# Reading the attention caches of a streaming encoder step by whole key rows through one place

### Which function is being tuned?

```python
aq, ak, av, iq, ik, iw, bq, bk, bv, gates = jnp.split(rmsnorm(x, g_attn) @ w_in, splits, axis=-1)
# keys and values: cached rows, then the new ones
ka_all = jnp.concatenate([ca_k, ak], axis=1)   # cache_a_k: (1, 8, 128, 8 heads, 64) float32, 2 MB
va_all = jnp.concatenate([ca_v, av], axis=1)   # cache_a_v, cache_b_k, cache_b_v: the same shape
oa = top-k attention (indexer scores pick the keys)
ob = band attention with a relative bias
merged = sigmoid(ga) * (oa @ w_br_a) + sigmoid(gb) * (ob @ w_br_b)
x = x + merged @ w_out
# PEER: 8 heads, top 16 experts each, 128 experts per token
h = rmsnorm(x, g_ffn)
a = gelu(einsum('nhkd,nd->nhk', u[e], h))
x = x + einsum('nhk,nhkd->nd', g * a, v[e])
```

### What was edited?

The two pairs of places become one place of 4096 values per partition, `cached`, at 2048 to 6144 of the arena. A whole tensor (2 MB) is read into it in four loads of two streams, in pieces of 2 KB (a key's eight heads); keys of a, values of a, keys of b and values of b follow one another. A load waits until the tensor before it is no longer read: values for the last transposes of the keys, keys of b for the last value product of a. The first loads wait for what was in the place before. The transposed keys `kcT` move to 0 to 2048. The sample's branch b scores move two positions later for the first pair (29.5 to 31.5) and one for the last, its softmax from 36.5 to 37, and a few others by half a position. The order of the loads in SyncE's queue changes with it.

```diff
-values_a=[27.5, 28, 28.5, 29.5], heads_b=26.5, score_b=[29.5, 31, 32.5, 33.5], soft_b=36.5,
-values_b=[39, 39.5, 40.5, 41], gates=[34, 35, 38, 41], gate_copy=[37.5, 37.5, 38.5, 41.5],
+values_a=[27.5, 28, 28.5, 29.5], heads_b=26.5, score_b=[31.5, 32.5, 33.5, 34.5], soft_b=37,
+values_b=[39.5, 40, 40.5, 41], gates=[34, 35, 38.5, 41], gate_copy=[38, 38, 39, 41.5],
...
-        raw = part(0, 2048).rearrange("p (s b c) -> p s b c", s=2, b=STREAMS)
-        kcT = part(2048, 2048).rearrange("p (s b c) -> p s b c", s=2, b=STREAMS)
+        kcT = part(0, 2048).rearrange("p (s b c) -> p s b c", s=2, b=STREAMS)
-        vc = part(4096, 2048).rearrange("p (s b c) -> p s b c", s=2, b=STREAMS)
+        cached = part(2048, 4096).rearrange("p (b c) -> p b c", b=STREAMS)
...
-            def cache_load(what, n):
-
-                br, hp = divmod(n, PAIRS)
-                src = i[f"cache_{'ab'[br]}_{what}"][0].rearrange("b k h d -> k b (h d)")[:, :, hp * P:hp * P + P]
-                if n >= 2:
-
-                    b2, hp2 = divmod(n - 2, PAIRS)
-                    if what == "k":
-                        sp.wait_ge(to(C, "transposed"), batch(C, "cache", b2, hp2, 1) + 1)
-                    elif n < 6:
-                        sp.wait_ge(to(C, "pv_done"), b2 * PAIRS + hp2 + 1)
+            def cache_load(n, pairs=range(PAIRS)):
+
+                src = i["cache_" + ("a_k", "a_v", "b_k", "b_v")[n]][0].rearrange("b k h d -> k b (h d)")
+                for m in pairs:
+                    if n == 0:
+                        sp.wait_ge(*[(to(B, "logits_done"), 2), (to(B, "logits_done"), 2), (to(C, "index_done"), 1),
+                                     (to(B, "pv_done"), 2 * PAIRS)][m])
+                    elif n == 2:
+                        sp.wait_ge(to(C, "pv_done"), PAIRS)
                     else:
-                        sp.wait_ge(to(C, "transposed"), batch(C, "cache", 1, hp, 1) + 1)
-                dst = raw if what == "k" or n >= 6 else vc
-                sp.dma_start(dst[:, n % 2], src).then_inc(S(f"{what}cache_in{n % 2}"), 16)
+                        sp.wait_ge(to(C, "transposed"), batch(C, "cache", n // 2, PAIRS - 1, 1) + 1)
+                    sp.dma_start(cached[:, 2 * m:2 * m + 2, :], src[:, 2 * m:2 * m + 2, :]).then_inc(S("cache_in"), 16)
...
-            sp.wait_ge(to(GL, "heads_ready"), 4)
-            cache_load("k", 0)
-            cache_load("k", 1)
+            cache_load(0, [0, 1])
             weights("second", "br_b")
...
+            cache_load(0, [3])
+            weights("second", "out0")
+            weights("second", "out1")
+            cache_load(0, [2])
             weights("second", "pq0")
             weights("second", "pq1")
-            cache_load("k", 4)
-            cache_load("k", 5)
+            cache_load(1)
             weights("second", "pq2")
-            cache_load("v", 2)
-            cache_load("v", 3)
             weights("second", "pq3")
-            cache_load("v", 4)
-            cache_load("v", 5)
-            cache_load("k", 6)
-            weights("sample", "gate0")
-            cache_load("k", 7)
-            for name in ("gate1", "gate2", "gate3"):
+            cache_load(2)
+            for name in ("gate0", "gate1", "gate2"):
                 weights("sample", name)
-                if name == "gate1":
-                    cache_load("v", 6)
-                    cache_load("v", 7)
+            cache_load(3)
+            weights("sample", "gate3")
...
-                        pe.wait_ge(S(f"kcache_in{n % 2}"), 16 * (n // 2 + 1))
+                        pe.wait_ge(S("cache_in"), 64 * (2 * br + 1))
-                            transposes(C, ("cache", br, hp, half), [raw[:, n % 2, b]
+                            transposes(C, ("cache", br, hp, half), [cached[:, b, hp * P:hp * P + P]
...
-                        pe.wait_ge(S(f"vcache_in{n % 2}"), 16 * (n // 2 + 1))
+                        pe.wait_ge(S("cache_in"), 64 * (2 * br + 2))
```

More of the change, by code:

```diff
@@ L831, in steps @@
                             if n == 0:
-                                act.wait_ge(to(B, "logits_done"), 2)
+                                act.wait_ge(to(GL, "heads_ready"), 4)
                             for half in range(2):
@@ L959, in put @@
                     elif t == 0 and first == 4 * TOKENS:
-                        act.wait_ge(to(C, "pair_scored"), 2 * PAIRS)
+                        act.wait_ge(to(C, "pv_done"), 2 * PAIRS)
                     elif t == 0 and first == 12 * TOKENS:
                         act.wait_ge(to(C, "logits_read"), 2)
-                    elif t == 0 and first == 0:
-                        act.wait_ge(to(C, "pv_done"), 2 * PAIRS)
                     elif t == 0 and first == 22 * TOKENS:
@@ L1186, in values @@
                     n = br * PAIRS + hp
-                    cached = vc if n < 6 else raw
                     if L is C:
-                        pe.wait_ge(S(f"vcache_in{n % 2}"), 16 * (n // 2 + 1))
+                        pe.wait_ge(S("cache_in"), 64 * (2 * br + 2))
                     for odd in range(2):
@@ L1205, in values @@
                             p0 = odd * 2 * P + b * NEW
-                            ins = pe.matmul(out, cached[:, n % 2, b, HD * odd:HD * odd + HD], probT[:, hp % 2, p0:p0 + NEW],
+                            ins = pe.matmul(out, cached[:, b, hp * P + HD * odd:hp * P + HD * odd + HD],
+                                            probT[:, hp % 2, p0:p0 + NEW],
                                             start=False, stop=b == STREAMS - 1, skip_group_check=True)
```

### What does the profiler show before the change?

How to read it: one execution, slowest core, us unless ns; L and a number is a source line. 1 busy time by engine, 2 the same in 40 slices (tenths; PEclk the granted TensorE clock), 3 DMA queues, 4 the chain that set the end, 5 groups by cost and what they waited for, 6 DMA issues and landing times.

```text
span 1309.3 us, 12979 instructions
## 1 busy us (share of the span) xinstructions
PE 1086.3 (83%) x4321; PEld 725.8 (55%) x4321; DVE 952.7 (73%) x2063; ACT 318.5 (24%) x844; POOL 665.7 (51%) x570
## 2 busy tenths in 40 slices
PE   6899999897768668564787737799999999999997
PEld 3344673443334567332456736666666666666665
DVE  3621288987699798996887999988966566666666
ACT  1332123232411212031556539920000000000000
POOL 2200058357465665566687565567644554444442
PEclk9999998998979879686887977789999999999999
DMA  9986589859999999999999987789999999999998
GB/s 334 359 304 228 208 307 363 335 204 381 354 372 340 393 331 382 375 382 349 369 375 328 367 314 248 231 309 405 401 410 410 409 410 409 410 409 409 409 409 332
DMA packets 167348, 460.63 MB, mean 352 GB/s; under 512 B 14913, under 2 KB 36849, under 8 KB 167025
## 3 DMA queue, kind: packets, MB, share of 16 engines
q0 software_dynamic: 74784, 271.66, 54.7%
q1 hardware_dynamic: 92496, 188.14, 38.8%
HBM read 453.41 MB, written 6.34 MB: 351 GB/s over the span
## 4 chain that ended last, share of the span: by engine, by line
DMA 39%; PE 25%; DVE 17%; ACT 8%; POOL 4%; SPq 4%; issue 3%; DVEq 0%; ACTq 0%; POOLq 0%
DMA rows_ring<-in_peer_v,expert 16%; DMA rows_ring<-in_peer_u,expert 13%; DVE rows_ring L1748 7%; PE accumA L1062 5%; POOL rows_ring L711 4%; PE accumB L1062 3%; DMA ring<-in_w_in 3%; ACT hot L997 3%; DVE x L1753 2%; PE accumB L1083 2%; PE wide L1310 2%; DMA arena<-in_cache_b_k 2%; PE wide L1222 2%; DMA arena<-in_w_out 2%; ACT arena L744 2%
## 5 line engine op out<-in xcount | busy, mean ns | idle before, releaser
L711 POOL DMA_INDIRECT rows_ring<-in_peer_u,expert x384 | 497.3, 1295 | 335.6 <-DVE dots L1748 240.6
L1748 DVE CUSTOM_DVE_ANT_0 rows_ring<-rows_ring,arena 128x1024 f32<-128x1024 f32 x384 | 459.6, 1224 | 119.3 <-DMA rows_ring<-in_peer_u,expert 116.5
L1362 PE MATMUL wide<-ring,arena 128*128 128x512 f32 x1024 | 441.9, 594 | 0.7 <-issue 0.7
L1362 PEld LDWEIGHTS wide<-ring,arena 128*128 128x128 f32 x1024 | 302.4, 296 | 139.8 <-issue 4.0
L1753 DVE SCALAR_TENSOR_TENSOR x<-rows_ring,dots,x 128x1024 f32<-128x1024 f32 x128 | 164.4, 1285 | 94.3 <-DMA rows_ring<-in_peer_v,expert 93.7
L711 POOL DMA_INDIRECT rows_ring<-in_peer_v,expert x128 | 125.7, 982 | 136.9 <-DVE x L1753 126.5
L1034 PE MATMUL transB<-ident,arena 128*128 128x128 f32 x165 | 31.1, 315 | 45.5 <-ACT arena L744 17.0
L744 ACT ACTIVATE arena<-transB 128x512 f32<-128x512 f32 (+2 forms) x44 | 24.7, 564 | 126.6 <-PE transB L1034 126.6
L1034 PEld LDWEIGHTS transB<-ident,arena 128*128 128x128 f32 x165 | 21.2, 159 | 53.7 <-ACT arena L744 19.6
L1347 PE MATMUL accumA<-arena,hot 128*128 128x128 f32 x128 | 23.0, 337 | 28.6 <-ACT arena L1000 18.4
L1062 PE MATMUL accumA<-ring,arena 128*128 128x512 f32 (+1 forms) x96 | 41.7, 593 | 5.2 <-DMA ring<-in_w_in 3.2
(11 more groups left out here) (297 smaller groups left out, 1410.1 us busy)
## 6 DMA issues: line engine op xcount, KB each, us to landing
ring<-in_peer_v SPq DMA_DIRECT2D x128, 512.0 KB, 6.8
arena<-in_w_in SPq DMA_DIRECT2D x15, 2048.0 KB, 15.7
ring<-in_w_in SPq DMA_DIRECT2D x9, 2048.0 KB
arena<-in_w_pq SPq DMA_DIRECT2D x7, 2048.0 KB, 17.4
ring<-in_w_pq SPq DMA_DIRECT2D x5, 2048.0 KB
arena<-in_w_out SPq DMA_DIRECT2D x4, 2048.0 KB, 14.3
arena<-in_w_br_a SPq DMA_DIRECT2D x3, 2048.0 KB, 13.2
ring<-in_w_br_b SPq DMA_DIRECT2D x3, 2048.0 KB
```

The source lines that it names most:

```text
L711: pool.indirect_dma_start(rowbuf[:, n % ROWS, :], None, u_rows if n < U_ROWS else v_rows, index).then_inc(S(f"rows{n % ROWS}"), 16)
L1362: return pe.matmul(wide[:, 2 * t + half, :], dense[t][:, :, b], vblock[:, b % VBLOCKS, half * 512:half * 512 + 512], start=b == 0, stop=b ...
L1748: v.tensor_tensor_reduce(row, row, h2[:, t, :], 1.0, 0.0, ALU.mult, ALU.add, dots[:, t, k:k + 1]).then_inc(S("row_used"), 1)
```

### What were the times without the change?

| what | value |
|---|---|
| time, median of 3 runs | 1313.95 us (1306.46 to 2206.62) |
| the profiled execution: its time, its span | 1311.09 us, 1309.3 us |
| granted TensorE clock, mean of the span | 0.907 |
| busy share PE, DVE, ACT, POOL | 83%, 73%, 24%, 51% |
| moved by DMA | 460.63 MB, mean 352 GB/s |
| packets of all; under 2 KB; under 512 B | 167348; 36849; 14913 |
| chain that ended last: DMA, PE, DVE | 39%, 25%, 17% |

### Faster or slower?

Slower: a run takes 0.99% more time than it did.

The changed kernel takes 1320.42 us (median of 20 runs), the kernel before 1308.64 us over as many: a ratio of 1.0099, 95% interval 1.0075 to 1.0123, some 12 us slower. The ratio leaves out two slow runs of the kernel before (1498.93 and 2206.62 us), without which its median is 1307.48 us. The profiled execution has a span of 1319.9 us beside 1309.3.

A forecast was written before the change was run, and what follows sets the result against it. VectorE was taken to set the pace from about 340 to 560 us, transfers close behind, with a bandwidth-bound end after 870. From the profiled 1311.09 us, 10 us of gain and 3 of stall gave 1304, 8 in 10 between 1290 and 1318.

The forecast's parts named there:

- The new stall: VectorE's query copy for the third pair, reached near 512 to 518 us, waits for its score: 0 to 7 us, say 3.
- The gain of 10 us from freer transfers: Larger pieces replace 8 MB in 512-byte pieces; VectorE saves 9 us waiting for gathered rows and 1 us for scores.
- Half of these waits, 9 us: VectorE's waits for gathered rows, 18 us in all from 400 to 570 us; half counted as won from freer transfers.
- The prediction's other sum, from 1313.95 us: For the whole kernel, 1313.95 less 10 plus 3 us was given as about 1306; the profiled run of 1311.09 would give 1304.
- The last stage moved along with its start: After 870 us the end is bandwidth bound and moves along with its start.
- The whole tensor landed: A whole cache tensor read into the one place should land in some 15 to 20 us; 17 us for branch b keys.
- TensorE's wait for the last branch b keys: TensorE's stall of 11.7 us for these keys goes; VectorE had waited only 1.2 us for their scores, 1 us counted won.
- The prediction's opposite way: Branch b keys land 35 us after their release, VectorE stalls some 20 us, the kernel ends near 1325 us.

### Why was the prediction wrong?

The prediction was 1304 us, 5 us below the middle of the kernel before over 20 runs; measured were 1320.42 against 1308.64, 12 us the other way.

**The main cause** is that the single place lets the branch b keys start only after the last value product of branch a, and that VectorE, which sets the pace there, waits for the scores made from them. The keys were issued at 499.7 us and had landed at 517.4; VectorE stood 8.1 us, from 517.3 to 525.3, for the scores of the first pair of heads. With the branch b keys not read, and as many bytes moved in their stead, issued some 5 us after the product, this wait was gone and the kernel took 0.9994 times the kernel before (0.9959 to 1.0029), against 1.0099 for the change; by the medians, 1310.46 beside 1307.45 us, some 3 us of the loss remained. With the old positions of the work put back into the changed kernel, VectorE came earlier to the same copy, stood 16.4 us, and the kernel took 1326.22 us.

**The new stall was seen and sized too small.** The prediction named this wait, placed VectorE's arrival at 512 to 518 us, the keys' landing near 513 and the first score near 519, and put the stall at 0 to 7 us, "say 3". VectorE arrived within that range, at 517.3, but the score was there only at 525.2. The place came free 3.5 us later than in the kernel before: the last value product ended at 499.6, not 496.1. The keys took 17.7 us to land, not 17. From landing to score took 7.8 us, not the 6 that were counted. TensorE had stood idle for the keys from 510.5 us, and in the stretch from 517 to 525 us its granted clock was 0.50, the lower of its two levels (1.2 GHz). In the run without the late keys it did not stand for them, its clock was 1.00 (2.4 GHz) where it did the same two transposes and scores, from 512 to 517 us, and they took 4.9 us. Busy time of the changed kernel (PE, PEld, DVE, ACT, POOL; clock, DMA share, GB/s), before, in and after TensorE's wait, then of the run without the late keys:

```profile
500.00:511.00 11.00, 8.81 (x72) 8.27 (x72) 10.83 (x44) 1.86 (x6) 4.46 (x5) 1.00 1.03 400
511.00:517.00 6.00, 0.00 (x0) 0.00 (x0) 5.83 (x25) 0.00 (x0) 4.07 (x4) 0.89 1.04 399
517.00:525.00 8.00, 6.19 (x44) 5.35 (x44) 0.23 (x2) 1.53 (x4) 0.35 (x1) 0.50 0.98 378
525.00:537.00 12.00, 8.80 (x88) 7.89 (x84) 7.06 (x17) 5.42 (x9) 5.71 (x4) 0.96 0.66 239
...
512.00:517.00 5.00, 3.63 (x47) 3.03 (x47) 4.86 (x19) 1.53 (x4) 3.37 (x3) 1.00 1.04 399
```

The prediction left two other waits of VectorE out. One position after the first copy VectorE needs the second pair, TensorE does routing queries ahead of it, and the copy waited 4.6 us: 12.7 us with the first. This second wait comes with the moved positions and not with the late keys: it was 5.0 us without the late keys, 4.2 us in the kernel before with the new positions, and 1.4 us in the changed kernel with the old ones. What it costs is small and not settled: the kernel before with the new positions took 1.0037 times as long (1.0002 to 1.0073), and without the late keys the ratio was the same with the new positions (0.9994) as with the old (0.9995). And the branch a keys were late in the one place too: TensorE stood 2.7 us for them, and VectorE 3.3 us, at 429 us, for a score of branch a. In the kernel before neither wait is there. VectorE's may be why the place came free late: with the old positions, where it did not occur, the last value product ended at 496.5 us.

**The gain of 10 us from freer transfers was not there.** This term failed outright. The prediction read the landing time of 27.6 us for half a megabyte of branch b keys, beside 17.4 for 2 MB of weights, as the price of 512-byte pieces. With those keys alone put back into 512-byte pieces in the changed kernel, the median load of half a megabyte landed after 12.5 us instead of 12.3, and all 2 MB in 19.7 us instead of 17.7. So the piece size explains little of the 27.6 us; those loads shared the queue and the engines with weights and gathered rows, which a time from issue to landing contains as well, and how much of it was theirs was not measured. The Trainium skill, page "DMA: Bandwidth & Descriptors", section "Specifications", puts the smallest transfer for full rate at 512 bytes. This case comes near that: the small pieces landed 2.0 us later than the 17.7 of the large ones.

Some transfer time was freed, about 8 us by the queue's share of the span (38.8% of 1309.3 us became 37.9% of 1319.9), but VectorE's waits for gathered rows did not go with it. With neither late keys nor moved positions they came to 16.1 us from 400 to 580 us, beside 17.5 in the kernel before, and the kernel took 0.9995 times as long (0.9966 to 1.0023). Half of these waits, 9 us, had been counted as won; the freed transfer time did not reach VectorE, though the transfer engines were busy 97% of a stretch there. Why the waits for rows stayed is open.

The two terms together give the miss: the forecast was 10 us of gain less 3 us of stall, and with no gain and 12.7 us of stall it would have been a kernel 12.7 us slower, near the 12 us measured. This agreement is in part luck, as the waits of one execution do not each cost their length in time. The prediction's other sum, from 1313.95 us, comes to 1307 and not 1306, which does not bear on the 1304.

**What held.** The last stage moved along with its start: the last 439 us of both kernels hold the same work at 402 GB/s, from 870 us in the kernel before and from 880 in the changed one. The whole tensor landed in 17.7 us, where 15 to 20 were forecast. TensorE's wait for the last branch b keys (11.7 us in the kernel before) went, in exchange for 6.9 us for the first; it could bring little, since VectorE had waited only 1.2 us for their scores. The prediction's opposite way, a long stall of VectorE for late keys, is what came, but not by the step it gave: that was a landing 35 us after the release and a stall of 20, and the keys landed after 17.7.

Not tried was a second place for the branch b keys alone, with everything else of the change kept and the result right.

### What carries over to other kernels?

When two buffers become one, write down for each load when its place comes free, when it lands, and when each engine reaches its first use; the engine that sets the pace must come last, with some microseconds to spare. Count all waits that hang on the late load, the second and third use too, and price the first work after the wait at what TensorE takes after it has stood still (here 7.8 us, not 4.9). A load's time to landing under traffic is no price of its piece size: compare equal bytes under equal traffic before counting a gain on it.

### What was not expected of the hardware?

Pieces of 512 bytes were hardly slower to land than pieces of 2 KB: 19.7 against 17.7 us for 2 MB, issued at the same place of the kernel. Issuing the four loads kept SyncE's queue 8.65 us instead of 1.90; the piece size is not all of that, as the four loads of branch b values, in 2 KB pieces too, kept it 6.24 us in the changed kernel. And after VectorE's stall the transfers ran dry: the rate was 399 GB/s from 511 to 517 us and 239 from 525 to 537. GpSimd, which gathers the rows, waited up to 9.6 us for VectorE to be done with one; with the old positions put back, the transfers moved nothing at all from 513 to 521 us. No further loss from this shows: VectorE's waits for gathered rows were 13.1 us from 400 to 580 us, beside 17.5 in the kernel before.
